# Half of a convolution's shifted input copied by VectorE instead of by transfers, with buffers returned piecewise

### What is the reference?

```python
def conformer_conv(x, buf, w_in, conv_w, conv_b, ln_g, ln_b, w_out):
    a = x @ w_in                                          # (B, L, 2D), D = 1024
    glu = a[..., :D_MODEL] * jax.nn.sigmoid(a[..., D_MODEL:])
    ext = jnp.concatenate([buf.astype(glu.dtype), glu], axis=1)   # (B, 30+L, D)
    c = depthwise_conv(ext, conv_w) + conv_b              # width 31
    c = jax.nn.silu(layernorm(c, ln_g, ln_b))
    return c @ w_out, ext[:, -(CONV_A_WIDTH - 1):]

def swiglu(x, w_in, w_down):
    gate, up = jnp.split(x @ w_in, 2, axis=-1)
    return (jax.nn.silu(gate) * up) @ w_down              # d_ff = 2816
```

### What was edited?

For the 16 prompt items, shifts 1 and 3 are still moved by transfers (8 instead of 16), and shifts 0 and 2 are copied by VectorE from one group of 32 partitions to another, in four operations of two copies. The sample items keep 16 transfers. When the prompt items are done, the next FFN may start with the hidden rows that lie over `glub`; the others wait for the whole convolution. The F slots are given back one by one. The sample items keep their float results in `glus2` instead of a slot. GpSimd instead of VectorE builds the weight stacks. A small state input is loaded at the start, the copy of two state tensors from HBM to HBM comes 350 us later, the output product of layer 2's mixer has another priority, and the scheduler's model of transfers and copies has other numbers.

```diff
--- before.py
+++ after.py
@@ -236,11 +236,17 @@
             self.streams[q].append(lambda e, out=out, in_=in_, sem=sem: e.dma_start(out=out, in_=in_).then_inc(sem, 16))
-            start += 0.55 if q == 'pool' else 0.07
+            start += 0.55 if q == 'pool' else 0.65
         self.efree[q] = start
...
             mb = 0.3
-        d = max(start + 1.2, self.dfree[q]) + mb / 0.2
+        if q == 'pool':
+            d = max(start + 1.2, self.dfree[q]) + mb / 0.2
+        else:
+            shared = self.dfree['pool'] > start + 1.0
+            d = max(start + 1.2, self.dfree[q]) + mb / (0.1 if shared else 0.2)
+            if shared:
+                self.dfree['pool'] += mb / 0.2
         self.dfree[q] = d
...
@@ -685,6 +692,7 @@
         YB_ROW = 14
+        GL_ROWS = 8 * (32 + GP) // NT
         yb_b = A.at(G0 + YB_ROW * NT * 2, [8, NT], BF16)
...
@@ -805,9 +813,9 @@
 
-        def copy_any(out, in_, reads, writes, eng=None):
+        def copy_any(out, in_, reads, writes, eng=None, sb=False):
             n = nfree(out)
-            ca, cd = n / 1200.0 + 0.19, n / 960.0 + 0.16
+            ca, cd = n / 1200.0 + (0.29 if sb else 0.19), n / (1920.0 if sb else 960.0) + 0.16
             if eng is None:
...
@@ -962,7 +970,7 @@
                         j = 2 * q + jj
-                        fl = xfl(k, nt) + ([gate14] if gate14 is not None and j >= YB_ROW else [])
+                        fl = xfl(k, nt) + ([gate[1]] if gate is not None and j >= gate[0] else [])
 
...
@@ -971,7 +979,7 @@
                         tok, b = yield Pe((k, q, jj, nt.idx, 0), lambda b: mm(b, kg), ids=xn_ids(nt), flags=fl, nb=1, banks=lane_banks(k), slots=[kg])
-                        S.spawn(ev(nt, j, None, up, b, tok))
+                        S.spawn(ev(nt, j, up, b, tok))
                         tok, b = yield Pe((k, q, jj, nt.idx, 1), lambda b: mm(b, ku), flags=(), nb=1, banks=lane_banks(k), slots=[ku])
...
@@ -1042,7 +1052,7 @@
                     wv.append(A.at(off, [64, 32], BF16))
-                    tok = p.op('dve', I.tensor_tensor(out=wv[i], in0=sstack.unsqueeze(1).broadcast_to([128, 64, 32]),
+                    tok = p.op('pool', I.tensor_tensor(out=wv[i], in0=sstack.unsqueeze(1).broadcast_to([128, 64, 32]),
                                                       in1=wex[:, i * 64:(i + 1) * 64].unsqueeze(2).broadcast_to([128, 64, 32]), op=ALU.mult),
...
@@ -1132,18 +1142,17 @@
                 b = i % 2
-                prs = []
                 if ct == 's':
...
                     ef = exts.rearrange("p c r s -> p c (r s)")
-                    for s_ in range(4):
+
+                    def piece(s_, q):
                         w = 512 if s_ < 3 else 496
-                        for q in range(4):
-                            prs.append((xrs[b][32 * s_:32 * s_ + 32, q, :, 0:w],
-                                        ef[32 * q:32 * q + 32, 2 * si:2 * si + 2, s_ * 16:s_ * 16 + w]))
+                        return (xrs[b][32 * s_:32 * s_ + 32, q, :, 0:w],
+                                ef[32 * q:32 * q + 32, 2 * si:2 * si + 2, s_ * 16:s_ * 16 + w])
                 else:
...
@@ -1154,16 +1163,26 @@
                         rd.append('glub_h')
-                    for s_ in range(4):
+
+                    def piece(s_, q):
                         w = NXR if s_ < 3 else NXR - 1
-                        for q in range(4):
-                            prs.append((xr[b][32 * s_:32 * s_ + 32, q, :, 0:w],
-                                        glub[32 * q:32 * q + 32, 4 * hf:4 * hf + 4, t0 + s_:t0 + s_ + w]))
+                        return (xr[b][32 * s_:32 * s_ + 32, q, :, 0:w],
+                                glub[32 * q:32 * q + 32, 4 * hf:4 * hf + 4, t0 + s_:t0 + s_ + w])
                 if i >= 2:
                     yield Flag(('xfree', k, i - 2))
-                    yield p.rt_w([('xr', b)])
-                tok = p.dma('sp', prs, ('xr', b), reads=rd, writes=[('xr', b)], mb=0.55)
-                S.set(('xr', k, i), p.t(tok))
+                    yield p.rt_w([('xr', b, 'd'), ('xr', b, 'v')])
+                sh = (0, 1, 2, 3) if ct == 's' else (1, 3)
+                t1 = t2 = p.dma('sp', [piece(s_, q) for s_ in sh for q in range(4)], ('xr', b), reads=rd,
+                                writes=[('xr', b, 'd')] + ([('xr', b, 'v')] if ct == 's' else []), mb=0.27 * len(sh))
+                for s_ in (0, 2) if ct != 's' else ():
+                    for q in (0, 2):
+                        fns = []
+                        for qq in (q, q + 1):
+                            o_, i_ = piece(s_, qq)
+                            fns.append(I.tensor_copy(out=o_, in_=i_))
+                        t2 = p.op('dve', fns, reads=rd, writes=[('xr', b, 'v')], cost=0.9)
+                        yield p.t(t2) - 0.3
+                S.set(('xr', k, i), max(p.t(t1), p.t(t2)))
 
...
@@ -1189,19 +1208,18 @@
                     if first:
-                        fkey = hf if ct == 's' else ct if hf == 0 else 4 + ct % 2
+                        fkey = 0 if ct == 's' else ct if hf == 0 else 4 + ct % 2
                         ids = [('fb', ct, c) for c in range(4 * hf, 4 * hf + 4)]
                         if ct == 's':
-                            yield Flag(('lnd', k, hf))
-                            p.inherit(ids, [('fb', hf, c) for c in range(4)])
-                            off = slot_off(PIDX[(g_, 'F', fkey)])
+                            p.inherit(ids, [('glus2', c) for c in range(4 * hf, 4 * hf + 4)])
+                            off = None
                         elif hf == 1 and ct >= 2:
...
                             off = yield from fslot(fkey, ids)
-                        FB[(ct, hf)] = A.at(off, [4, n], F32)
+                        FB[(ct, hf)] = glus2[:, 4 * hf:4 * hf + 4, :] if ct == 's' else A.at(off, [4, n], F32)
                         if ch >= 2:
...
@@ -1221,10 +1239,13 @@
                                                         rhs=rhs, start=(r == 0), stop=(r == 7)))
-                            return p.op('pe', fns, reads=[('xr', x), ('W', c // 2)], writes=[pid], cost=8 * (n / 2400.0 + 0.0145))
+                            return p.op('pe', fns, reads=[('xr', x, 'd'), ('xr', x, 'v'), ('W', c // 2)], writes=[pid], cost=8 * (n / 2400.0 + 0.0145))
                         tok, b = yield Pe((k, -2, i, c), fn, flags=[('xr', k, i), ('Wok', k, c // 2)], nb=1, banks=[2, 3, 4, 5, 6, 7])
...
                     S.set(('xfree', k, i))
+                    if i == 2 * NCT - 1:
+                        S.set(('convm', k))
+                p.inherit([('g', n, j) for n in range(3) for j in range(GL_ROWS, NJ)], new + [('fb', 's', c) for c in range(8)])
                 S.set(('convd', k))
...
@@ -1238,7 +1259,7 @@
                 yield p.t(t2)
-                t3 = copy_any(cbv[:, cc, 0:n], fv, [('fb', ct, c)], [('cb', cbx, cc)])
+                t3 = copy_any(cbv[:, cc, 0:n], fv, [('fb', ct, c)], [('cb', cbx, cc)], sb=True)
                 CN[(ct, hf)] = CN.get((ct, hf), 0) + 1
...
@@ -1323,20 +1344,25 @@
             def after():
+                yield Flag(('convm', k))
+                yield Flag(('tails', k))
+                p.inherit([('g', n, j) for n in range(3) for j in range(GL_ROWS)], [x for x in new if x[0] == 'glub'] + ['glub_h', 'glub_p'])
+                nextlane((GL_ROWS, ('convd', k)))
                 yield Flag(('convd', k))
-                yield Flag(('tails', k))
                 for i in range(4):
                     lent_close((g_, 'W', i), [('W', i)])
-                p.inherit(G_ALL, new)
-                nextlane()
-                for ct in list(range(NCT)) + (['s'] if smp else []):
+                for ct in [3] + (['s'] if smp else []):
                     yield Flag(('lnd', k, ct))
-                for i in range(4):
-                    extra = [('fb', 's', c) for c in range(4 * i, 4 * i + 4)] if smp and i < 2 else []
-                    lent_close((g_, 'F', i), [('fb', i, c) for c in range(4)] + extra)
                 for i in range(2):
-                    lent_close((g_, 'F', 4 + i), [('fb', ct, c) for ct in (i, i + 2) for c in range(4, 8)])
                     lent_close((g_, 'C', i), [(nm, i, c) for nm in ('cb', 'sq') for c in range(4)])
+
+            def fclose(i):
+                yield Flag(('lnd', k, i))
+                lent_close((g_, 'F', i), [('fb', i, c) for c in range(4)])
+                if i >= 2:
+                    lent_close((g_, 'F', 2 + i), [('fb', ct, c) for ct in (i - 2, i) for c in range(4, 8)])
+            for i in range(NCT):
+                S.spawn(fclose(i))
             S.spawn(after())
...
@@ -1353,7 +1379,7 @@
                 yield p.rt_w(G_ALL)
-                p.dma('sp', [(zs[:, :, 0:2, :].rearrange("p c r s -> p c (r s)"), sbT[:, :, :])], 'sbT', writes=['zs_st'], mb=0.1)
+                p.op('dve', I.tensor_copy(out=zs[:, :, 0:2, :].rearrange("p c r s -> p c (r s)"), in_=zst), reads=['zst'], writes=['zs_st'])
             if smp:
...
```

(20 more changed lines are left out.)

### What did one profiled run look like?

How to read it: one execution, slowest core, us unless ns; L and a number is a source line. 1 busy time by engine, 2 the same in 40 slices (tenths; PEclk the granted TensorE clock), 3 DMA queues, 4 the chain that set the end, 5 groups by cost and what they waited for, 6 DMA issues and landing times.

```text
span 4893.2 us, 84296 instructions; the slowest of 8 cores (4874.5 to 4893.2 us)
## 1 busy us (share of the span) xinstructions
PE 4689.6 (96%) x31254; PEld 2780.1 (57%) x31254; DVE 1719.6 (35%) x2962; ACT 1371.3 (28%) x2580; POOL 617.1 (13%) x1102
## 2 busy tenths in 40 slices
PE   7986999999999999999999978999999999999999
PEld 4544555545656456565656555656565555656564
DVE  3233423245232352326332335232542325232532
ACT  2223322224121341214222224121332224222421
POOL 2110101011010110102111002010110102110110
PEclk9997999999999999999999988999999999999999
DMA  9344725344434343341736137443443524425271
GB/s 172 49 86 95 126 53 91 61 80 76 77 68 75 69 85 70 72 87 26 134 91 128 31 87 133 76 82 70 83 87 61 100 53 89 92 47 111 46 128 41
DMA packets 149984, 401.68 MB, mean 82 GB/s; under 512 B 19967, under 2 KB 59007, under 8 KB 149566
## 3 DMA queue, kind: packets, MB, share of 16 engines
q0 software_dynamic: 88592, 319.79, 37.4%
q1 hardware_dynamic: 60990, 76.49, 5.9%
HBM read 682.92 MB, written 12.71 MB: 142 GB/s over the span
## 4 chain that ended last, share of the span: by engine, by line
PE 88%; SPq 4%; DMA 3%; DVE 2%; issue 2%; ACT 1%; POOL 0%; DVEq 0%; ACTq 0%; POOLq 0%
PE ps L82 86%; SPq L238 4%; PE ps L83 2%; DVE big L87 1%; DMA big<-xp 1%; DMA big<-big 1%; ACT big L84 1%; DVE big L85 1%; DMA big<-sbT 1%; POOL big L85 0%; DVE big L86 0%; DVE big L88 0%; DVEq L166 0%; ACTq L166 0%; POOL big L238 0%
## 5 line engine op out<-in xcount | busy, mean ns | idle before, releaser
L82 PE MATMUL ps<-big 128*128 128x384 bf16 (+5 forms) x29758 | 4627.1, 327 | 163.3 <-DMA big<-big 113.6
L82 PEld LDWEIGHTS ps<-big 128*128 128x128 bf16 (+1 forms) x29758 | 2690.7, 100 | 2026.1 <-issue 258.7
L84 ACT ACTIVATE big<-ps 128x384 f32<-128x384 f32 (+5 forms) x1612 | 960.0, 604 | 2848.6 <-PE ps L82 2429.2
L85 DVE TENSOR_TENSOR big<-ps,big 128x384 bf16<-128x384 f32 (+7 forms) x1374 | 855.6, 623 | 1886.1 <-PE ps L82 1868.6
L87 DVE SCALAR_TENSOR_TENSOR big<-big 128x1024 f32<-128x1024 f32 (+8 forms) x555 | 585.9, 1060 | 200.3 <-POOL big L85 110.0
L238 POOL DMA_DIRECT2D big<-wst x608 | 327.3, 542 | 2516.9 <-PE ps L82 2356.8
L85 POOL TENSOR_TENSOR big<-big 128x1 f32<-128x1 f32 (+2 forms) x434 | 269.8, 623 | 1705.0 <-DVE big L86 1397.6
L84 ACT ACTIVATE big<-big 128x1024 bf16<-128x1024 f32 (+7 forms) x449 | 348.3, 791 | 482.3 <-DVE big L87 304.1
L86 DVE TENSOR_SCALAR big<-big 128x1 f32<-128x1 f32 (+4 forms) x463 | 82.4, 179 | 804.6 <-ACT big L84 792.0
L83 PE MATMUL ps<-big 128*128 128x128 bf16 x1496 | 114.0, 220 | 30.7 <-DVE big L87 18.4
L83 PEld LDWEIGHTS ps<-big 128*128 128x128 bf16 x1496 | 95.9, 99 | 77.0 <-issue 50.9
(11 more groups left out here) (9 smaller groups left out, 22.2 us busy)
## 6 DMA issues: line engine op xcount, KB each, us to landing
big<-wst POOLq DMA_DIRECT2D x608, 512.0 KB, 7.7
big<-gains SPq DMA_DIRECT2D x52, 512.0 KB, 10.3
big<-big SPq DMA_DIRECT2D x192, 71.0 KB, 2.5
big<-xp SPq DMA_DIRECT2D x16, 512.0 KB, 9.4
yp<-big SPq DMA_DIRECT2D x16, 512.0 KB, 4.1
big<-big SPq DMA_DIRECT2D x64, 70.8 KB, 2.2
big<-big SPq DMA_DIRECT2D x48, 64.0 KB, 2.2
big<-dwx SPq DMA_DIRECT2D x4, 512.0 KB, 3.9
```

What stands on the lines that cost most here:

```text
L82: 'matmul': lambda e, *a, **k: e.matmul(*a, **k),
L84: 'activation': lambda e, *a, **k: e.activation(*a, **k),
L85: 'tensor_tensor': lambda e, *a, **k: e.tensor_tensor(*a, **k),
```

### What were the times without the change?

| | |
|---|---|
| time, median of 3 runs | 4897.21 us (lowest 4894.9) |
| profiled execution, its own time | 4894.69 us |
| its span, slowest core | 4893.2 us (other cores from 4874.5) |
| TensorE (PE) busy | 4689.6 us, 96% |
| VectorE (DVE) busy | 1719.6 us, 35% |
| ScalarE (ACT) busy | 1371.3 us, 28% |
| GpSimd (POOL) busy | 617.1 us, 13% |
| DVE COPY 128x1024 bf16 from PSUM, mean of one | 461 ns |
| mean granted TensorE clock, share of full | 0.982 |

### What was expected?

TensorE was taken to bound the kernel, busy for all but some 4% of the span, with gains only where it stands still. Terms 56 + 20 + 15 = 91 us gave 4806 us, range 4758 to 4860.

### What happened to the run time?

Run time went down by 3.0%.

The changed kernel takes 4758.68 us (median; lowest 4757.22) against 4897.21 us. The ratio to the kernel before is 0.9696, 95% interval [0.9634, 0.9758]: faster by 3.0%. Some executions of nearly every kernel here were disturbed; ratios leave those out, and where a median would hold them the lowest time is given.

A forecast was written before the change was run, and what follows sets the result against it.

The forecast's parts named there:

- the order changes elsewhere, neither with a clear sign: Whole kernel: the order of instructions changes outside the convolution loads; no clear sign and no size given.
- SyncE's issues to be the limit: Convolution stage: the chain runs through SyncE's queue; a load's 16 issues take some 10.4 us, against 8.4 us of TensorE an item.
- Halved queue, 56 us: Convolution's 16 prompt loads: half the issues, 5.2 us of queue, fits under one TensorE item; 3.5 us back each, 56 us.
- FFN beneath the samples' loads, 20 us: Four sample loads: the next FFN may start beneath them; 20 us of idle from 460 to 500 us and its neighbour.
- Clock, 15 us: Convolution stages: TensorE's granted clock, 0.70 to 0.79, should rise as the gaps close; about 15 us.
- VectorE off the path: Prompt loads: eight VectorE copies cost about 4 us a load, off the path since VectorE is busy 8.1 of 40 us.
- GpSimd's weight stacks, no sign given: Weight stacks: GpSimd now builds them; no clear sign and no size given.

### Why was the prediction right in its range and wrong in its terms?

The forecast was 4806 us, range 4758 to 4860, and a change within 2% had the larger chance (0.55 against 0.42 for more). Measured were 4758.68 us, faster by 3.0%: 0.7 us inside the lower edge, which is luck. The gain was 138.5 us where the sum gave 91.

**Main cause of the result.** The kernel before lost 113.6 us of TensorE's time in waits for the convolution's shifted input, and the change removes 109.8 of them; the same matmuls also kept TensorE busy for 33.8 us less. More of the removed waits comes from the order of TensorE's instructions than from the copies. With nothing but the scheduler's price of an issue on SyncE set from 0.07 to 0.65 us, every transfer the same, the kernel before went to 0.9852 [0.9797, 0.9906] of its time, the wait from 113.6 to 28.1 us. With VectorE's copies alone it went to 0.985 [0.9831, 0.9869], the wait to 45.9 us. These are not to be added, since either hides the same wait: in the full change, taking the copies out costs 29 us (lowest times 4785.87 and 4757.22 us), putting the scheduler's old numbers back costs 53 us (4810.29 us). Each run has an order of its own, so the 29 and 53 us are the worth of each part with the order that follows from it.

**The step that failed** is the dismissal of the new order in half a sentence ("the order changes elsewhere, neither with a clear sign"). The forecast took TensorE's work between two items as given and shortened the load beneath it. That work is what the scheduler hands out by its prices, and the diff changed the one price of these transfers that was wrong by a factor of nine. The rows for it were at hand: 0.60 us an issue in the chain, 0.07 in the diff. It also took SyncE's issues to be the limit throughout; from 305 to 480 us of the kernel before, in group 0's convolution, SyncE itself waited 51.9 us for the rows that the loads copy, and 2.0 us with the one price mended.

**Halved queue, 56 us.** The forecast halved the issues of each prompt load and took back 3.5 us for each of 16. As a change by itself this was about right: with the copies alone the idle time before the prompt's matmuls that ends on a transfer went from 89.3 to 24.9 us. With the order right, it is worth 29 us in all.

**FFN beneath the samples' loads, 20 us.** The forecast let the next FFN's early start fill the waits for the samples' loads. These waits did go, from 24.3 to 3.8 us, but by the order: they were gone (0.0 us) with the scheduler's numbers alone, stayed gone (2.8 us, none of it for a load) with the early start and the piecewise returns undone, and came back (24.5 us) with the old numbers in the changed kernel. The early start and the returns brought 13.5 us (4770.75 against 4757.22 us), and it lies right behind: from 440 to 480 us TensorE's idle time is 4.2 us with them and 13.9 us without.

**Clock, 15 us.** TensorE's busy time fell by 33.8 us for the same number of matmuls; 23.3 us of it is in the prompt's convolution, from 356 to 287 ns a matmul. The clock rose as the gaps closed, as was argued (mean granted clock 0.84 to 0.97 from 300 to 560 us); the term was less than half of what came.

**VectorE off the path.** Right: its 128 copies take 60.1 us in all, 469 ns each. TensorE's waits for VectorE's copies (L88) are 4.0 us, from 4.1, and those for the `tensor_tensor` operations (L85) 14.9 us, from 17.5. The figure that was used, 461 ns for a 128x1024 copy, was a mean over several shapes; kept apart, that copy takes 691 ns, so the agreement is luck.

**GpSimd's weight stacks, no sign given.** They cost at one place at least. At the start of group 0's convolution TensorE waits 8.8 us for a VectorE operation (`scalar_tensor_tensor`, L87) that is stretched while GpSimd builds the stacks (last section). This wait is in all four runs that build the stacks on GpSimd and in none of the four that build them on VectorE, where no VectorE operation lasts over 2.5 us. All of TensorE's waits for L87 before transposes (L83) rose from 18.4 to 34.3 us, but that is not all the stacks': they are 26.1 us with the one number alone. What putting the stacks back on VectorE would bring was not run.

**Left out.** TensorE's idle time from 1000 to 1100 us, in layer 1's mixer, fell from 12.1 to 3.1 us, and from 1700 to 1800 us, around layer 2's mixer, from 6.1 to 0.0 us. Before, ScalarE waited 12.5 us for the small state input in the first of these, a transfer that took 29.1 us to land:

```profile
ACT big L84 <- DMA big<-sbT: 12.5, 1, 12.5
```

The three runs that put one part into the kernel before (the copies, all the numbers, the one number) idle 12.8 to 16.1 and 6.1 to 6.8 us there; the three that take one part out of the changed kernel (the copies, the early start with the returns, the numbers) idle 3.6 to 4.1 and at most 0.3 us. So some 15 us of the gain belong to none of the parts that were tried, but to what is left of the change. For the first stretch the wait above points to the state's early load; for the second the priority in layer 2 is the nearest candidate. No run has either by itself, so neither is shown.

### What carries over to other kernels?

Where a program's order comes from a cost model, hold its prices against the trace first: one number that is nine times too small cost this kernel some 1.5%, and mending it needed no new instruction. Before crediting a shorter transfer, ask what the bottleneck engine could have done meanwhile; a wait can be removed by making the load shorter or by placing other work before it, and the two gains overlap. Undo each part of a large change singly as well as trying it alone, since only the pair shows the overlap (here 29 against 73 us for the copies, by lowest times).

### What did the runs show of the hardware?

A VectorE copy of 32 partitions x 1136 bf16 between groups of 32 partitions takes 446 ns on average with the copies alone in the kernel before, eight of them per load. In the changed kernel the mean is 469 ns, because one of the 128 copies lasts 3.23 us beside a weight stack on GpSimd:

```profile
L88 DVE COPY big<-big 32x1136 bf16<-32x1136 bf16 x128 | 57.1, 446 | 4.1
```

```profile
L88 DVE COPY big<-big 32x1136 bf16<-32x1136 bf16 x128 | 60.1, 469 | 4.3
```

The Trainium skill, "Vector Engine (DVE) Microarchitecture Reference", section 3.8, states that an operation of up to 32 partitions may write to any group of 32 without extra cost. The trace of the copies alone agrees: of a load's eight copies the two that stay within their group take 442 and 448 ns on average, the six others 444 to 450. The Trainium skill, "VectorE: DVE Perf Modes", section on the TRN2 errata, gives a fixed term of about 150 cycles beside four elements a cycle for such bf16 copies; an estimate by that page, 1136 / (4 x 0.96) + 156 = 452 ns, agrees with the 446 ns.

TensorE's granted clock follows the gaps closely. Two stretches of 20 us in the same stage, before and then after, with 12.2 and 19.3 us of work: a mean of 0.75, split between the levels of 2.4 and 1.2 GHz, against the full 2.4 GHz.

```profile
340.00:360.00 20.00, 12.22 (x280) 10.18 (x281) 4.28 (x12) 5.95 (x15) 0.00 (x0) 0.75 0.55 106
```

```profile
340.00:360.00 20.00, 19.26 (x447) 15.10 (x448) 14.35 (x38) 9.96 (x27) 0.00 (x0) 1.00 0.22 51
```

VectorE and GpSimd got in each other's way. A VectorE operation on 64x1024 elements, 1273 ns on average in the kernel before, took 8.16 us beside GpSimd's weight stacks in the changed one, and held TensorE up (start, us, what; GpSimd, VectorE and TensorE in turn):

```profile
305.21 11.36 POOL L85 TENSOR_TENSOR big<-big 128x2048 bf16<-128x2048 f32 x4
...
309.49 8.16 DVE L87 SCALAR_TENSOR_TENSOR big<-big 64x1024 bf16<-64x1024 f32 x1 [3.37 <-POOL big L85]
...
317.80 0.58 PE L83 MATMUL ps<-big 64*128 64x64 bf16 x8 [8.77 <-DVE big L87]
```

The Trainium skill, "SBUF — State Buffer", section "Who interferes with whom", states that a VectorE instruction with two SBUF inputs contends with a GpSimd instruction that reads SBUF, and that the later one waits. The rows agree that VectorE is held, but not that it is held by one instruction only: it starts at 309.49 us, 0.13 us behind the second of GpSimd's three stacks there, a third follows from 312.95 us, and it ends at 317.65 us, 1.1 us after that one (316.57 us). A weight stack itself takes 3758 ns on GpSimd and took 2282 ns on VectorE.
